# A hybrid attention block on eight cores: mixer output weights kept in the place of the K/V projection weights, first loads and sine tables reordered

## The diff under test

The two tiles `wfk` and `wfv` are allocated so that they outlive the projections. Behind the last chunk, while the last queries and gates are projected, `w_o_mla` and `w_o_fox` are loaded into them; `wout` alone has a new tile. The empty step and the 16 load steps ahead of the output stage are gone; the 8 loads of `wout` are placed in the stage's first block, and those of `wff1` are spread 1, 3 and 4 over the three blocks. At the start, the tokens' tiles are issued first, the gain behind the first of them, the positions and rotary constants ahead of the biases, and all weights but `wC` and the first quarter of `wfk` wait until a token tile has landed. The first sine table is computed ahead of the first norms; the other four are computed together on GpSimd in chunk 0, with one sine instruction of 2048 elements, stored to device memory (`TAB`), and loaded when they are needed. Before, each was computed on GpSimd and ScalarE where it was needed.

```diff
+        wfk = sb0("wfk", [128, 4, 8, 128], BF16)
+        wfv = sb0("wfv", [128, 8, 512], BF16)
...
+        x_dma = []
+        for t in range(4):
+            sA_load(0, t)
+            x_dma.append(P.ins[-1])
+            if t == 0:
+                gbcA, t_gbcA = load_gains(sbY, "gbcA", [0])
+
+        def landed(t):
+            return [Tok([x_dma[t]])]
...
-        for t in range(4):
-            sA_load(0, t)
...
         P.dma("act", lambda e: e.dma_start(out=rc[:], in_=ropec_h.ap()), [], [], [t_pos])
         P.op("dve", lambda e: e.tensor_copy(out=posf[:], in_=posi[:]), [t_pos], [t_posf], n=80)
...
+            wload(wfk[:, m].rearrange("p a b -> p (a b)"), w_fk_h.ap()[m], t_wfk[m], [] if m == 0 else landed(m))
+        wload(wuk[:], w_uk_h.ap(), t_wuk, landed(3))
+        wload(wfv[:].rearrange("p a b -> p (a b)"), w_fv_h.ap(), t_wfv, landed(3))
+        wload(wuv[:], w_uv_h.ap(), t_wuv, landed(3))
+        P.dma("act", lambda e: e.dma_start(out=b_fv[:], in_=bcast_rows(b_in_h, C_FV, 512)), landed(3), [], [t_bfv])
+        P.dma("act", lambda e: e.dma_start(out=b_cq[:], in_=bcast_rows(b_in_h, C_CQ, 256)), landed(3), [], [t_bcq])
...
+        MAGIC = 12582912.0
+        TAB = dscr("TAB", [4, 128, 512], F32).ap()
+        t_TAB = [Tok() for _ in range(4)]
+        big = wG[:].rearrange("p a b -> p (a b)")
+        tabs = big[:, 0:4096].bitcast(F32)
+        t_tabs = Tok()
+
+        def rope_angles(eng, dst, kq, tok_dst, first, n0):
+            a3 = dst.rearrange("p (n f) -> p n f", n=16)
             posb3 = bass.AP(posf, n0, [[80, 128], [1, 16], [0, 32]])
             invb3 = bass.AP(rc, 0, [[64, 128], [0, 16], [1, 32]])
             shb3 = bass.AP(rc, 32, [[64, 128], [0, 16], [1, 32]])
-            P.op("dve", lambda e: e.tensor_tensor(out=a3, in0=posb3, in1=invb3, op=ALU.mult), [t_pos, t_posf], [ta])
-            P.op("dve", lambda e: e.tensor_tensor(out=a3, in0=a3, in1=shb3, op=ALU.add), [ta], [ta])
-            P.op("dve", lambda e: e.tensor_scalar(out=tq, in0=ang, scalar1=float(1.0 / (2 * PI)), scalar2=None, op0=ALU.mult), [ta], [ta])
-            P.op("dve", lambda e: e.tensor_copy(out=ki, in_=tq), [ta], [t_qtmp])
-            P.op("dve", lambda e: e.tensor_copy(out=tq, in_=ki), [t_qtmp], [ta])
-            P.op("dve", lambda e: e.scalar_tensor_tensor(out=ang, in0=tq, scalar=float(-2 * PI), in1=ang, op0=ALU.mult, op1=ALU.add), [ta], [ta])
-            P.op("dve", lambda e: e.tensor_scalar(out=ang, in0=ang, scalar1=-PI, scalar2=PI, op0=ALU.max, op1=ALU.min), [ta], [ta])
-            P.op("act", lambda e: e.activation(out=dst, in_=a3, func=AF.Sin), [ta], [tok_dst])
+            w = Tok()
+            P.op(eng, lambda e: e.tensor_tensor(out=a3, in0=posb3, in1=invb3, op=ALU.mult), [t_pos, t_posf], [w], n=512)
+            P.op(eng, lambda e: e.tensor_tensor(out=a3, in0=a3, in1=shb3, op=ALU.add), [w], [w], n=512)
+            P.op(eng, lambda e: e.tensor_scalar(out=kq, in0=dst, scalar1=float(1.0 / (2 * PI)), scalar2=MAGIC, op0=ALU.mult, op1=ALU.add), [w], [w])
+            P.op(eng, lambda e: e.tensor_scalar(out=kq, in0=kq, scalar1=-MAGIC, scalar2=float(-2 * PI), op0=ALU.add, op1=ALU.mult), [w], [w])
+            P.op(eng, lambda e: e.tensor_tensor(out=dst, in0=dst, in1=kq, op=ALU.add), [w], [w], n=512)
+            P.op(eng, lambda e: e.tensor_scalar(out=dst, in0=dst, scalar1=-PI, scalar2=PI, op0=ALU.max, op1=ALU.min), [w],
+                 ([tok_dst] if first else []), ([] if first else [tok_dst]), n=512)
...
+        rope_angles("dve", csb[:, 0].rearrange("p n f -> p (n f)"), big[:, 4096:5120].bitcast(F32), t_csb[0], True, 0)
+        P.op("act", lambda e: e.activation(out=csb[:, 0], in_=csb[:, 0], func=AF.Sin), [t_csb[0]], [t_csb[0]], n=512)
+        sin0 = P.ins[-1]
...
+        def rope_tables():
+            for k in range(4):
+                rope_angles("pool", tabs[:, k * 512:(k + 1) * 512], big[:, 5120 + k * 1024:6144 + k * 1024].bitcast(F32), t_tabs, k == 0, 16 * (k + 1))
+            P.op("act", lambda e: e.activation(out=tabs, in_=tabs, func=AF.Sin), [t_tabs], [t_tabs], n=2048)
+            for k in range(4):
+                P.dma("sp", lambda e: e.dma_start(out=TAB[k], in_=tabs[:, k * 512:(k + 1) * 512]), [t_tabs], [t_TAB[k]])
+            for tk_ in t_wG:
+                tk_.writers = [P.ins[-1 - k] for k in range(4)] + [sin0]
+                tk_.gen_deps = list(tk_.writers)
...
-            rope_pool(csb[:, k % 2], t_csb[k % 2], 16 * k)
-            P.op("act", lambda e: e.activation(out=csb[:, k % 2], in_=csb[:, k % 2], func=AF.Sin), [t_csb[k % 2]], [t_csb[k % 2]], n=512)
+            P.dma("sp", lambda e: e.dma_start(out=csb[:, k % 2].rearrange("p n f -> p (n f)"), in_=TAB[k - 1]), [t_TAB[k - 1]], [t_csb[k % 2]])
         def rope_own():
-            rope_pool(cso[:], t_cso, 64)
-            P.op("act", lambda e: e.activation(out=cso[:], in_=cso[:], func=AF.Sin), [t_cso], [t_cso], n=512)
+            P.dma("sp", lambda e: e.dma_start(out=cso[:].rearrange("p n f -> p (n f)"), in_=TAB[3]), [t_TAB[3]], [t_cso])
...
+            if p == 0:
+                out.insert(len(slots[0]) + 3, (0.0, rope_tables))
...
+        wom = wfk[:].rearrange("p a b c -> p (a b c)").rearrange("p (k d) -> p k d", d=D)
+        wof = wfv[:].rearrange("p a b -> p (a b)").rearrange("p (k d) -> p k d", d=D)
+        wow_toks = []
+
+        def wo_load(i_):
+            wt_, wh_, kc = (wom, w_om_h, i_) if i_ < 4 else (wof, w_of_h, i_ - 4)
+            tk = Tok([r for t_ in (t_wfk if i_ < 4 else [t_wfv]) for r in t_.readers])
+            wow_toks.append(tk)
+            P.dma("pool", lambda e: e.dma_start(out=wt_[:, kc, :], in_=wh_.ap()[:, kc * D:(kc + 1) * D]), pace(), [], [tk])
+        for i_ in range(8):
+            qs_.insert(4 + 3 * i_, (0.0, lambda i_=i_: wo_load(i_)))
...
-        wow = sbM("wow", [128, 16, D], BF16)
-        wow_toks = [T2() for _ in range(16)]
-        wom, wof, wout = wow[:, 0:4], wow[:, 4:8], wow[:, 8:16]
+        wout = sbM("wout", [128, 8, D], BF16)
+        wow_toks += [T2() for _ in range(8)]
...
-        for wt_, wh_, tk_, nk in ((wom, w_om_h, t_wom, 4), (wof, w_of_h, t_wof, 4), (wout, w_out_h, t_wout, 8)):
+        for wt_, wh_, tk_, nk in ((wout, w_out_h, t_wout, 8),):
...
-        ps = [(14.0, lambda: None)] + [(3.0, s_) for _, s_ in wo_steps]
+        ps = []
         for j in range(3):
             ps_j = ot_steps(j) + post_steps(j)
-            for kc in range(3):
-                if 3 * j + kc < 8:
-                    ps_j.insert(11 + 4 * kc, (0.0, lambda n=3 * j + kc: ff1_load(n)))
+            if j == 0:
+                for n_, w_ in enumerate(wo_steps):
+                    ps_j.insert(11 + 2 * n_, w_)
+            for kc in range((1, 3, 4)[j]):
+                ps_j.insert((30 if j == 0 else 11) + 3 * kc, (0.0, lambda n=(0, 1, 4)[j] + kc: ff1_load(n)))
```

More of the change, by code:

```diff
@@ L700, in build_program @@
         hT_toks = [[Tok() for _ in range(4)] for _ in range(2)]
-        gbcA, t_gbcA = load_gains(sbY, "gbcA", [0])
         hTo = sbY("hTo", [128, 8, 512], BF16)
@@ L740, in build_program @@
         wC, t_wC = wtile("wC", [128, 8, 168])
-        wfk, _ = wtile("wfk", [128, 4, 8, 128])
         t_wfk = [Tok() for _ in range(4)]
-        wfv, t_wfv = wtile("wfv", [128, 8, 512])
+        t_wfv = Tok()
         wuk, t_wuk = wtile("wuk", [128, 512])
@@ L774, in build_program @@
         col_specs = [(b_fk, b_in_h, C_FK, 4), (b_fq, b_in_h, C_FQ, 4), (b_g, b_in_h, C_GA, 16), (g_kv, kv_a_norm_h, 0, 1), (g_q, q_a_norm_h, 0, 2)]
[L775 to L790, removed]
         csb = sbY("csb", [128, 2, 16, 32], F32)
@@ L801, in build_program @@
         P.op("dve", lambda e: e.tensor_copy(out=posf[:], in_=posi[:]), [t_pos], [t_posf], n=80)
+        r_ = 0
+        colv = []
+        for _, h_, off, C_ in col_specs:
+            P.dma("act", lambda e: e.dma_start(out=rowt[r_:r_ + C_, :], in_=bass.AP(h_, off, [[128, C_], [1, 128]])), [], [], [t_rowt])
+            colv.append((r_, C_))
+            r_ += C_
+        nrow = r_
+        P.dma("act", lambda e: e.dma_start(out=b_ckr[:, 0:160], in_=bcast_rows(b_in_h, C_CKV, 160)), [], [], [t_bckr])
+        P.dma("act", lambda e: e.dma_start(out=b_ckr[:, 160:168], in_=bcast_rows(b_in_h, C_F, 8)), [], [], [t_bckr])
+        for m in range(4):
+            wload(wfk[:, m].rearrange("p a b -> p (a b)"), w_fk_h.ap()[m], t_wfk[m], [] if m == 0 else landed(m))
[4 more added lines that the diff above has]
+        P.dma("act", lambda e: e.dma_start(out=b_cq[:], in_=bcast_rows(b_in_h, C_CQ, 256)), landed(3), [], [t_bcq])
         yp, _, ytk = ynext()
@@ L1131, in build_program @@
             sA_load(1, t)
[L1132 to L1146, removed]
@@ L1472, in w2 @@
             def w2(kc):
-                return wow[:, kc, :] if kc < 16 else wff2b[:, kc - 16, :]
+                if kc < 8:
+                    return (wom if kc < 4 else wof)[:, kc % 4, :]
+                return wout[:, kc - 8, :] if kc < 16 else wff2b[:, kc - 16, :]
             def load_x1(row0):
```

## What the kernel has to compute

```python
h = rms_norm(x, ln_pre_mix)
z = h @ w_in + b_in        # split: c_q 256, c_kv 128, k_r 32, fq/fk/fv 512 each, f_logit 8, two gates 1024 each
# mixer A: latent attention, 8 heads, 64 + 32 rotary dimensions
q_mla = [q_nope, rope(q_rot, positions)] ; k_mla = [c_kv @ w_uk, rope(k_r, positions)] ; v = c_kv @ w_uv
o_mla = causal_attention(...) ;            y_mla = o_mla @ w_o_mla
# mixer B: forgetting attention, 8 heads of 64, logits + F_t - F_s, F = cumsum(log_sigmoid(f_logit))
o_fox = causal_attention(...) ;            y_fox = o_fox @ w_o_fox
merged = sigmoid(ga_logit) * y_mla + sigmoid(gb_logit) * y_fox
x = x + rms_norm(merged @ w_out, ln_post_mix)
u = rms_norm(x, ln_pre_mlp) @ w_ff1
x = x + rms_norm(square(relu(u)) @ w_ff2, ln_post_mlp)     # d_model 1024, d_ff 4096, S 8192, batch 2
```

## Where the time went without the edit

| | before |
|---|---|
| time, median of 3 runs | 2210.44 us (2207.97 to 2212.71) |
| the profiled execution: its time, and its span | 2212.57 us, 2211.0 us |
| spans of the 8 cores | 2197.2 to 2211.0 us, granted clock 0.982 to 0.986 |
| TensorE (PE) busy | 2076.6 us, 94% of the span |
| ScalarE (ACT) busy | 1465.4 us, 66% |
| VectorE (DVE), GpSimd (POOL) busy | 729.0 us (33%), 329.3 us (15%) |
| moved by DMA | 306.49 MB, mean 139 GB/s |

### Profiler output for the unedited kernel

The page is one execution under the profiler, slowest core; times in us unless marked ns, Lnnn a source line. Parts: engine busy times, 40 slices in busy tenths (PEclk is TensorE's granted clock), DMA queues, the critical chain, the costliest instruction groups (busy, mean ns, idle before and its releaser), DMA issues.

```text
span 2211.0 us, 39300 instructions; the slowest of 8 cores (2197.2 to 2211.0 us)
## 1 busy us (share of the span) xinstructions
PE 2076.6 (94%) x11810; PEld 1033.8 (47%) x11810; DVE 729.0 (33%) x1400; ACT 1465.4 (66%) x2143; POOL 329.3 (15%) x416
## 2 busy tenths in 40 slices
PE   3887999999999999999999999898999999999997
PEld 2444655455555455554444344443443444444443
DVE  3665766235544234333110112315231341010101
ACT  3664665888778898778999997876789341212121
POOL 3311301021100011000000011112210232222221
PEclk8898999999999999999999999999999999999999
DMA  6776997367765465543335968777645244020201
GB/s 160 176 201 149 224 199 184 108 149 184 163 148 129 124 163 141 133 111 92 95 93 144 199 166 193 206 175 194 178 139 160 87 158 167 20 76 20 77 1 58
DMA packets 164610, 306.49 MB, mean 139 GB/s; under 512 B 40603, under 2 KB 98870, under 8 KB 161462
## 3 DMA queue, kind: packets, MB, share of 16 engines
q1 hardware_dynamic: 154400, 273.50, 45.1%
q0 software_dynamic: 8800, 29.84, 8.6%
q10 hardware_dynamic: 1206, 0.63, 0.1%
HBM read 254.11 MB, written 88.01 MB: 155 GB/s over the span
## 4 chain that ended last, share of the span: by engine, by line
PE 84%; DMA 5%; ACT 3%; issue 3%; DVE 2%; SPq 1%; ACTq 0%; POOL 0%; DVEq 0%; POOLq 0%
PE sp L616 20%; PE oa L643 18%; PE sp L1432 6%; PE sp L1498 5%; PE yb L1103 5%; PE yb L911 4%; PE yb L903 4%; PE oa L1498 2%; PE yb L1498 2%; PE yb L1346 2%; PE oa L1432 2%; PE yb L1432 2%; ACT PT L627 2%; DMA rc<-ropec 1%; PE yb L1364 1%
## 5 line engine op out<-in xcount | busy, mean ns | idle before, releaser
L627 ACT ACTIVATE PT<-sp 128x1024 bf16<-128x1024 f32 (+1 forms) x1088 | 1030.1, 984 | 218.1 <-PE sp L616 111.8
L616 PE MATMUL sp<-QQ,KT 96*128 96x512 bf16 (+20 forms) x2560 | 648.3, 340 | 33.1 <-ACT PT L627 27.0
L643 PE MATMUL oa<-PT,VV 128*65 128x512 bf16 (+13 forms) x2560 | 635.9, 340 | 0.5 <-ACT PT L627 0.5
L643 PEld LDWEIGHTS oa<-PT,VV 128*65 128x65 bf16 x2560 | 252.7, 112 | 204.9 <-issue 4.8
L616 PEld LDWEIGHTS sp<-QQ,KT 96*128 96x128 bf16 (+1 forms) x2560 | 206.2, 98 | 299.9 <-issue 192.4
L1432 PE MATMUL sp<-h2T,wff 128*128 128x512 bf16 x640 | 142.5, 379 | 0.2 <-issue 0.2
L1103 PE MATMUL yb<-hTo,wG 128*128 128x512 bf16 x512 | 135.0, 382 | 5.7 <-DVE eg L1107 4.1
L911 PE MATMUL yb<-wfv,hT 128*128 128x512 bf16 x432 | 108.6, 389 | 5.4 <-DVE kst L487 2.0
L1107 DVE TENSOR_SCALAR eg<-yb,colb 128x512 f32<-128x512 f32 x64 | 47.8, 750 | 195.4 <-ACT sgst L1113 62.9
L623 PE MATMUL sp<-maskTs,ident 128*128 128x64 bf16 (+1 forms) x576 | 108.7, 190 | 0.0
L1435 ACT ACTIVATE rl<-sp 128x512 bf16<-128x512 f32 x80 | 47.6, 595 | 86.3 <-PE sp L1432 77.2
(11 more groups left out here) (311 smaller groups left out, 2420.2 us busy)
## 6 DMA issues: line engine op xcount, KB each, us to landing
xt<-xb SPq DMA_DIRECT2D x64, 512.0 KB
VV<-Vm SPq DMA_DIRECT2D x40, 520.0 KB
VV<-Vf SPq DMA_DIRECT2D x40, 520.0 KB
KT<-KTm SPq DMA_DIRECT2D x80, 256.0 KB
KT<-KTf SPq DMA_DIRECT2D x80, 256.0 KB
KT<-KR SPq DMA_DIRECT2D x80, 128.0 KB
Vf<-vst SPq DMA_DIRECT2D x16, 520.0 KB
Vm<-vmst SPq DMA_DIRECT2D x16, 520.0 KB
```

The source lines that it names most:

```text
L616: P.op("pe", lambda e: e.matmul(SP[sp][:, bi * 512 + off:bi * 512 + off + N], lhsT=KT[0:dk, ks, (kb % 16) * 128:(kb % 16 + 1) * 128], rhs= ...
L627: P.op("act", lambda e: e.activation(out=PT[:, pt_, 0:tot], in_=SP[sp][:, 0:tot], func=AF.Exp, scale=scale), st[0:len(grp)], [pttok], n=tot)
L643: P.op("pe", lambda e: e.matmul(OA[a][0:65, c0:c0 + N], lhsT=VV[:, vs, vo:vo + 65], rhs=PT[:, pt_, off:off + N], start=st_, stop=sp_), [pt ...
```

## Measured

Change in run time: -0.69%.

| | before | after |
|---|---|---|
| time, median of 14 runs each | 2210.41 us | 2200.67 us |
| ratio, after to before | | 0.9931, 95% interval 0.9909 to 0.9953 |
| profiled execution: its time, and its span | 2212.57, 2211.0 us | 2198.02, 2196.4 us |
| spans of the 8 cores in it | 2197.2 to 2211.0 us | 2170.4 to 2196.4 us |
| TensorE busy | 2076.6 us | 2070.1 us |

The account below looks back on a forecast made before the run. The prediction took TensorE, busy for 94% of the span, to bound the kernel. It took 13 us for the start and 3 us for the output stage from 2210.4 us, giving 2194 us, with 8 chances in 10 for 2180 to 2207 us.

Parts of the forecast that it names:

- TensorE bounds the kernel: Whole kernel: TensorE is busy for 94% of the span, so time is won only where it idles or runs slowly.
- The start: From 40 to 80 us: VectorE stands behind the late rotary constants; 22.7 us can be recovered, of which 13 us are credited.
- Holding the weights back: First 40 us and first chunk: weights still come at 206 GB/s, GpSimd's four tables take 30 us; so only 13 us credited.
- The feared slow course: Second chunk: long GpSimd work stalls TensorE, half clock for some 20 us more, giving 2218 us; chance of slower 0.07.
- The output stage: Mixer's output stage: weights already there let it start behind the projections and fill idle time of 5.0 and 11.2 us; 3 us.
- One sum for all cores: Whole kernel: a single sum, 2210.4 - 13 - 3 = 2194 us, with no difference between the cores.
- The clock: From 40 to 80 us: besides idling for 15.1 us, TensorE works at granted clock 0.50 and 0.74, which costs 7.6 us.

## Afterwards

### Why the prediction was right, and where it was off

The main cause of the measured 0.7% is twofold. At the start, the transfer of the rotary constants no longer stands behind the loads of biases and weights; moving just these constants ahead, with nothing else changed, gave a ratio of 0.9956, about 10 us. In the last attention block (block 3) the mixer's output stage is spread from right behind the projections on, with its weights already there; this part alone gave 0.9970, about 7 us. What limits the second is also shown: for each pair of heads the softmax denominators are loaded, inverted, stored to device memory and read back, and these round trips, issued one after the other, spread the cores over 21.5 us in the first half of block 3 of the profiled execution; the slowest core makes the time.

- *TensorE bounds the kernel, so only its idle and slow stretches can give time.* Right at the start. Attention block 2 and the end behind the attention, where the change takes nothing away, moved by 1.2 us and 0.3 us. In block 3 it does not hold as the profile counts: on two cores near the median, with the same 2672 products at the same clock, TensorE's idle time fell by 3.6 us and its busy time by 9.1 us (517.4 to 508.2 us), though the prediction had its own work unchanged. Why is not shown.
- *The start: the transfer of the constants holds VectorE, and with it TensorE; of 22.7 us of idle time and lost clock 13 us come back.* Mechanism right, size near. The first attention product came 12.0 us earlier on the median core, and 9.9 us earlier with the constants alone moved; kernels with the same new start differed by 3 us among themselves. By 80 us the slowest core's TensorE had done 46.3 us of work at full clock (14.44 x 0.96 + 9.01 + 23.38) instead of 29.4 us (12.14 + 4.80 x 0.50 + 20.12 x 0.74), 17 us ahead; 3 of them it lost again in the next 30 us, in which it did 23.1 us (24.59 at 0.94) and before 26.2 us. A busier DMA does not explain this: its engines show 88% busy in these 30 us after the change and 103% before.
- *Holding the weights back, and four sine tables on GpSimd in the first chunk, cost part of the gain.* Not seen. Neither helped nor hurt in sum: the whole start took the same time as the constants alone, although the value weights landed at 41.1 us and not at 35.7 us. The tables left attention block 0 2.7 us shorter, and block 1 4.8 us longer. The feared slow course, in which the tables stall the second chunk, did not come; GpSimd was busy for 30.2 of the 40 us from 40 us on, and TensorE was busy for 32.4 us of them at full clock.
- *The output stage: its early start is worth 3 us.* This is the term that was mis-sized. On the median core block 3 fell by 10.3 us in the whole change and by 12.8 us with this part alone. The prediction saw the 5 us of idle time in the early stretch and the 11.2 us in the later one, and took 3 of 16. With an empty step of cost 62 put ahead of the stage, the weights still loaded early, the kernel took 2226.6 us, about 30 us more; so the early weights alone bring nothing, and how the stage's work is spread over the block decides over more than 25 us. In that run the stage's first products came as early as in the changed kernel and the rest of them late, so that it is the early start which brings the gain is likely but not shown.
- *One sum for all cores.* The prediction spoke of no difference between the cores, and this is what made the sum come out near the time. The median core gained 23.2 us in the profiled executions and 21 us in the mean of the ten whose times lie behind the ratio, not 16. The slowest core's distance from it grew by 7 to 8 us, with the spread of the last block's first half, which was 7 us before and 21.5 us after. With the eight round trips of a block issued together, the spread was 6.5 us and the kernel took 2183.8 us, a ratio of 0.9887; with them left out 2175.4 us, 0.9852. An error of 5 to 7 us too little and one of 7 to 8 us the other way thus met near 2194 us, and that was luck.
- *The clock.* The prediction counted idle TensorE twice, as idle time and as lost clock, and the traces agree. On the slowest core after the change it was busy for 20.0 and 17.5 us of two stretches of 25 us, and the granted clock was 0.93 and 0.80 in them; on a fast core of the same execution it was busy for 24.3 and 24.8 us of the same stretches, at 1.00. The Trainium skill, "TensorE: Matmul & The Clock Gate", Part 1, says that the lower level is the default and activity lifts it; the four stretches fit that.

### What to carry to other kernels

In the first microseconds, issue the small transfers that an in-order engine needs first ahead of the large ones; moving three small loads ahead did here what a reworked start did (a ratio of 0.9956 for either). When work moves to an earlier place, ask which latencies its old place hid: a round trip through device memory that other work had covered can become the chain, and here it was cheaper by 12 us to issue all eight of a block ahead of the first use than one by one. Look at the spread over the cores as well as at the slowest one, since a gain on the median core that the slowest lacks is time still to be had.

### What was not expected of the hardware

A store of 4 KB took 5.0 to 10.0 us to land while the DMA engines were 72 to 83% busy, and what waited for such stores differed from core to core in one execution with the same program: SyncE's queue waited 6.4 us for them in 55 us on the slowest core and 0.4 us on a fast one. In the 25 us that held the longest of them, the slowest core had TensorE busy for 20.0 us and a fast one for 24.3 us. And a small transfer issued at 9.5 us, behind biases and weights, landed at 40.4 us, as the constants did before, issued at 8.1 us and landed at 41.0 us: what was issued behind the large loads landed about when the last of the weights did (40.8 us), although these stood on another engine's queue, and 13 us after the last large load of its own queue (28.0 us). In the changed kernel, where most weights and the two larger biases are held back, the transfer issued at 6.9 us landed after 11.9 us.
